# A four-layer decoder trunk on one core: final norm, hidden order, key padding, and the attention front reordered

## The diff under test

Five things are changed. (1) In each feed-forward unit, ScalarE and VectorE take the high and low part of the previous hidden unit ahead of the current one's activation and product, and VectorE splits the unit's down weights ahead of moving the hidden unit. (2) The keys are written once by GpSimd (two sums a tile and not four) and transposed in two blocks and not four; ScalarE copies them into two buffers whose other 64 partitions are zero, and the scores contract over 128 rows. The rows of the attention's output have one buffer and not two. (3) The final norm is made apart for the two token tiles: products with the gain ahead of the norm's factor, the square sum of the second tile in two halves, its scaling shared by ScalarE (left half, stored from ScalarE's queue) and VectorE (right half). (4) The first down weights of the attention are loaded ahead of its second and third input units, and split ahead of the stage: by ScalarE behind the last pieces of the first input unit, by VectorE between the residual and the norm of the second tile. (5) TensorE transposes the second key tile and the first query tile inside the projection of queries, and the splits on ScalarE and VectorE are regrouped around it.

```diff
 def rope_writes(n):
-    return 4 * n if n <= 2 else 8 + 2 * (n - 2)
+    return 2 * n
+def q_chunk(half, t):
+    return (2 * half + t) % 3
...
# SyncE, attention
+                    load_out(o, s, 0)
                     for q in (1, 2):
                         load_in(u + q, s, ATTN_COLS[q])
-                    load_out(o, s, 0)
                     load_out(o + 1, s, UNIT)
...
# GpSimd
-                if n < 2:
-                    dst = kd_tok[:, n, :].rearrange("p (h c e d) -> p c h e d", h=heads, c=2, e=2)
-                    dsts = [dst[:, 0], dst[:, 1]]
-                else:
-                    dsts = [q_tok[:, n % 2, :].rearrange("p (h e d) -> p h e d", h=heads, e=2)]
-                for to in dsts:
-                    pool.tensor_tensor(to[:, :, 0, :], a[:, :, 0, :], b[:, :, 1, :], ALU.subtract).then_inc(rope_out, 1)
-                    pool.tensor_tensor(to[:, :, 1, :], a[:, :, 1, :], b[:, :, 0, :], ALU.add).then_inc(rope_out, 1)
+                tok = k_tok[:, n, :] if n < 2 else q_tok[:, n % 2, :]
+                to = tok.rearrange("p (h e d) -> p h e d", h=heads, e=2)
+                pool.tensor_tensor(to[:, :, 0, :], a[:, :, 0, :], b[:, :, 1, :], ALU.subtract).then_inc(rope_out, 1)
+                pool.tensor_tensor(to[:, :, 1, :], a[:, :, 1, :], b[:, :, 0, :], ALU.add).then_inc(rope_out, 1)
...
# ScalarE, feed-forward
                     def middle(j, par):
+                        hidden_hi(f, j - 1, (c + par + 1) % 2)
                         silu(c + j, u + j, 0)
-                        hidden_hi(f, j - 1, (c + par + 1) % 2)
...
                     if next_u:
                         split_in(next_u, next_u % 2, (1, 2, 3))
+                    if next_u and STAGES[s + 1] == ATTN:
+                        split_out(OUT_BASE[s + 1], OUT_BASE[s + 1] % 2)
...
# ScalarE, attention
-                        to = kT[:, :, t * P:(t + 1) * P] if n < 2 else \
-                            qT[:, HALF * (n // 2 - 1):HALF * (n // 2), t * P:(t + 1) * P]
-                        act.activation(to, tp4[t], ACT.Copy).then_inc(qkT_ready, 1)
+                        if n >= 2:
+                            act.activation(qT[:, q_chunk(n // 2 - 1, t), :, :], tp4[t], ACT.Copy).then_inc(qkT_ready, 1)
+                            return
+                        for to in range(2):
+                            for of in range(2):
+                                last = act.activation(kT[to][to * HD:(to + 1) * HD, of::2, t * P:(t + 1) * P],
+                                                      tp4[t][of * HD:(of + 1) * HD, 0:2, :], ACT.Copy)
+                        last.then_inc(qkT_ready, 1)
...
                     qk_out(0)
+                    split_out(o + 1, (o + 1) % 2, (0,))
                     qk_out(1)
-                    split_out(o, o % 2)
                     qk_out(2)
                     act.activation(warm[:, :], minus_half[:, :], ACT.Exp)
+                    split_out(o + 1, (o + 1) % 2, (1,))
                     qk_out(3)
                     exps(0)
-                    split_out(o + 1, (o + 1) % 2, (0,))
...
# ScalarE, end
+            squares(last, 0)
+            act.wait_ge(rstd_ready, 2 * last + 1)
+            act.wait_ge(xg_ready, 1)
+            act.activation(fin[:, 0, :], fin[:, 0, :], ACT.Copy, scale=rstd[:, 2 * last:2 * last + 1]).then_inc(fin_first, 1)
+            for half in range(2):
+                part = slice(half * W, (half + 1) * W)
+                act.wait_ge(x_ready, 4 * (last - 1) + 2 + half + 1)
+                act.activation(gated[:, part], x[:, 1, part], ACT.Square, scale=1.0 / math.sqrt(D),
+                               accum_out=fin_sq[:, half:half + 1]).then_inc(fin_sq_ready, 1)
+            act.wait_ge(fin_rstd_ready, 1)
+            act.activation(fin[:, 1, 0:W], fin[:, 1, 0:W], ACT.Copy,
+                           scale=rstd[:, 2 * last + 1:2 * last + 2]).then_inc(fin_left, 1)
+            act.dma_start(out[0, P:2 * P, 0:W], fin[:, 1, 0:W]).then_inc(stored, 16)
...
# VectorE, feed-forward
                     def middle(j, par):
+                        hidden_lo(c + j - 1, (c + par + 1) % 2)
                         hidden(c + j, 0, (hT_moved, (NJ - 1) * f + j))
-                        hidden_lo(c + j - 1, (c + par + 1) % 2)
                         split_in(u + j + 1, (u + par + 1) % 2, (0, 1, 2))
                         hidden(c + j, 1)
                         split_in(u + j + 1, (u + par + 1) % 2, (3,))
+                        split_out(o + j, (o + par) % 2)
                         move_hidden(c + j)
-                        split_out(o + j, (o + par) % 2)
...
# VectorE, attention
                     rope_products(1)
-                    split_in(u + 2, (u + 2) % 2, range(PIECES))
+                    split_in(u + 2, (u + 2) % 2, (0, 1, 2))
                     rope_products(2)
-                    split_out(o, o % 2)
+                    split_in(u + 2, (u + 2) % 2, (3,))
+                    split_out(o + 1, (o + 1) % 2, (0,))
                     rope_products(3)
...
# VectorE, between stages
+                        if t == 1 and STAGES[s + 1] == ATTN:
+                            split_out(OUT_BASE[s + 1], OUT_BASE[s + 1] % 2)
                         norm_lo(m + 1, t)
...
# VectorE, end (of both halves of a tile before, of the right half of the second tile after)
-                    dve.scalar_tensor_tensor(out=fin[:, t, part], in0=x[:, t, part], scalar=rstd[:, i:i + 1],
-                                             in1=g_fin[:, part], op0=ALU.mult, op1=ALU.mult).then_inc(fin_ready, 1)
+            dve.tensor_tensor(fin[:, 0, :], x[:, 0, :], g_fin, ALU.mult).then_inc(xg_ready, 1)
+            residual(last, 1, 0.5, (0,))
+            dve.tensor_tensor(fin[:, 1, 0:W], x[:, 1, 0:W], g_fin[:, 0:W], ALU.mult).then_inc(xg_ready, 1)
+            residual(last, 1, 0.5, (1,))
+            dve.scalar_tensor_tensor(out=fin[:, 1, W:D], in0=x[:, 1, W:D], scalar=rstd_last,
+                                     in1=g_fin[:, W:D], op0=ALU.mult, op1=ALU.mult).then_inc(fin_right, 1)
...
# TensorE, attention
-                                             qT[ps, h // 2, t * P:(t + 1) * P], kT[ps, h // 4, 0:keys],
+                                             qT[:, q_chunk(h // 8, t), h % 8 // 2, :], kT[h % 2][:, h // 4, 0:keys],
...
                     queries(1, 0)
                     transpose_qk(0)
-                    queries(1, 1)
+                    queries(1, 1, range(0, HALF))
                     transpose_qk(1)
+                    queries(1, 1, range(HALF, HALF + 2))
                     transpose_qk(2)
-                    queries(2, 0, range(0, 2))
+                    queries(1, 1, range(HALF + 2, KD))
                     score(0)
                     score(1)
-                    queries(2, 0, range(2, 4))
+                    queries(2, 0, range(0, HALF + 1))
                     transpose_qk(3)
-                    queries(2, 0, range(4, KD))
+                    queries(2, 0, range(HALF + 1, KD))
```

More of the change, by code:

```diff
@@ L160, in build @@
         rstd = sb("rstd", [P, 2 * 7])
+        fin_sq = sb("fin_sq", [P, 3])
         minus_half = sb("minus_half", [P, 1])
@@ L184, in build @@
         q_tok = scratch[:, 0:1024].rearrange("p (t n) -> p t n", t=NT)
[L185 to L189, removed]
+        k_tok = scratch[:, 1024:1536].rearrange("p (t n) -> p t n", t=NT)
+        o_tok = scratch[:, 1024:1536]
+        v_tok = scratch[:, 1536:2048].rearrange("p (t n) -> p t n", t=NT)
+        qT = scratch[:, 2048:3584].rearrange("p (c h n) -> p c h n", c=3, h=HALF)
+        kT_both = scratch[:, 3584:5632]
+        kT = [scratch[:, 3584:4608].rearrange("p (h n) -> p h n", h=NKV),
+              scratch[:, 4608:5632].rearrange("p (h n) -> p h n", h=NKV)]
         pT = scratch[:, 5632:6656].rearrange("p (s n) -> p s n", s=2)
@@ L255, in build @@
         pads_ready = sem("pads_ready")
+        k_pads_ready = sem("k_pads_ready")
         c_ready = sem("c_ready")
@@ L283, in build @@
         o_ps_T = sem("o_ps_T")
-        fin_ready = sem("fin_ready")
+        xg_ready = sem("xg_ready")
+        fin_sq_ready = sem("fin_sq_ready")
+        fin_eps_ready = sem("fin_eps_ready")
+        fin_rstd_ready = sem("fin_rstd_ready")
+        fin_first = sem("fin_first")
+        fin_left = sem("fin_left")
+        fin_right = sem("fin_right")
         stored = sem("stored")
@@ L369, in _ @@
                     sp.dma_start(g_fin, ln_final.partition_broadcast(P)).then_inc(g_fin_landed, 16)
-            sp.wait_ge(fin_ready, 2)
+            sp.wait_ge(fin_first, 1)
             sp.dma_start(out[0, 0:P, :], fin[:, 0, :]).then_inc(stored, 16)
[L373 to L376, removed]
+            sp.wait_ge(fin_right, 1)
+            sp.dma_start(out[0, P:2 * P, W:D], fin[:, 1, W:D]).then_inc(stored, 16)
             sp.wait_ge(stored, 16 * (NT + 1))
@@ L402, in rope_sums @@
                     pool.wait_ge(qk_ps, n - 1)
-                if n < 2:
```

(114 more changed lines are left out.)

## What the kernel has to compute

```python
# layer i; mixer 0 is the convolution, mixer 1 the attention
x = x + 0.5 * swiglu(rmsnorm(x, ln_ff1[i]), w_ff1_in[i], w_ff1_out[i])
x = x + mixer[i % 2](rmsnorm(x, ln_mix[i]))
x = x + 0.5 * swiglu(rmsnorm(x, ln_ff2[i]), w_ff2_in[i], w_ff2_out[i])
# at the end: rmsnorm(x, ln_final)

def swiglu(x, w_in, w_out):
    gate, up = jnp.split(x @ w_in, 2, axis=-1)
    return (jax.nn.silu(gate) * up) @ w_out

# attention: 16 query heads, 4 key/value heads of 64, window 128, rotary, one sink per head
s = einsum(q, k) / sqrt(64)                      # masked to the window
p = softmax(concat([s, sink]))[..., :-1]
y = einsum(p, v).reshape(B, S, 1024) @ w_o
```

## Where the time went without the edit

| what | value |
|---|---|
| median of 3 runs | 932.0 us |
| the profiled execution: its time, its span | 934.83 us, 933.0 us |
| TensorE busy | 921.5 us (99%) |
| VectorE, ScalarE, GpSimd busy | 732.5, 439.0, 29.6 us |
| stretch 646 to 745 us (around the attention): TensorE busy of 99.0 us | 97.48 us |
| stretch 745 to 925.9 us (the last feed-forward): TensorE busy of 180.9 us | 180.44 us |
| from TensorE's last pass to the end | 7.1 us |
| L808, moves of the hidden units: VectorE, 640 of them, mean | 193.4 us, 302 ns |
| L736 and L743, low parts of weights: VectorE, mean | 1226 and 1222 ns |
| L1210, transposes of token rows: TensorE, 72 of them | 10.3 us |
| granted TensorE clock | 0.998 |

### Its profile

How to read it: one execution, slowest core, us unless ns; L and a number is a source line. 1 busy time by engine, 2 the same in 40 slices (tenths; PEclk the granted TensorE clock), 3 DMA queues, 4 the chain that set the end, 5 groups by cost and what they waited for, 6 DMA issues and landing times.

```text
span 933.0 us, 12953 instructions
## 1 busy us (share of the span) xinstructions
PE 921.5 (99%) x4192; PEld 756.9 (81%) x4192; DVE 732.5 (79%) x1288; ACT 439.0 (47%) x615; POOL 29.6 (3%) x55
## 2 busy tenths in 40 slices
PE   9999999999999999999999999999999999999996
PEld 6888888888888888888888888888878878888885
DVE  6988788768657988888889888786676689888884
ACT  6453544456444534445364353544565473444432
POOL 1000000000000000000000000000411000000000
PEclk9999999999999999999999999999999999999999
DMA  8775665447634665656458565664350187565622
GB/s 283 221 221 181 201 202 180 158 160 269 225 126 145 206 202 180 222 172 202 144 170 253 169 201 181 200 201 136 136 181 14 42 278 231 183 221 179 199 91 72
DMA packets 122101, 168.83 MB, mean 181 GB/s; under 512 B 8588, under 2 KB 98772, under 8 KB 122068
## 3 DMA queue, kind: packets, MB, share of 16 engines
q1 hardware_dynamic: 121936, 168.35, 56.3%
q10 hardware_dynamic: 132, 0.04, 0.0%
HBM read 167.31 MB, written 1.05 MB: 180 GB/s over the span
## 4 chain that ended last, share of the span: by engine, by line
PE 88%; DVE 5%; DMA 2%; issue 2%; POOL 1%; ACT 1%; SPq 0%; DVEq 0%; POOLq 0%; ACTq 0%
PE acc L1160 28%; PE proj L1144 18%; PE proj L1145 18%; PE proj L1146 18%; DVE scratch L808 2%; DMA raw_out<-in_w_ff_out 1%; DVE in_lo L736 1%; PE tp L1197 1%; DVE out_lo L743 1%; PE proj L1221 1%; POOL scratch L409 1%; PE tp L1210 1%; DMA raw_in<-in_w_ff_in 1%; PE proj L1363 1%; PE acc L1389 1%
## 5 line engine op out<-in xcount | busy, mean ns | idle before, releaser
L1144 PE MATMUL proj<-in_hi,xT_hi 128*128 128x512 f32 x840 | 329.1, 392 | 0.4 <-issue 0.4
L1146 PE MATMUL proj<-in_hi,xT_lo 128*128 128x512 f32 x840 | 327.1, 389 | 0.0
L1145 PE MATMUL proj<-in_lo,xT_hi 128*128 128x512 f32 x840 | 326.8, 389 | 0.0
L736 DVE TENSOR_TENSOR in_lo<-raw_in,in_hi 128x1024 fp32r<-128x1024 f32 x208 | 246.2, 1226 | 37.2 <-ACT in_hi L439 37.1
L439 ACT ACTIVATE in_hi<-raw_in 128x1024 fp32r<-128x1024 f32 x208 | 208.7, 1050 | 13.7 <-PE proj L1146 5.8
L483 ACT ACTIVATE gated<-proj,rstd 128x256 f32<-128x256 f32 x88 | 41.6, 473 | 338.6 <-PE proj L1146 338.5
L808 DVE STREAM_TRANSPOSE scratch<-gated 32x128 f32<-32x128 f32 x640 | 193.4, 302 | 8.3
L1144 PEld LDWEIGHTS proj<-in_hi,xT_hi 128*128 128x128 f32 x840 | 157.7, 188 | 34.8 <-issue 2.4
L1146 PEld LDWEIGHTS proj<-in_hi,xT_lo 128*128 128x128 f32 x840 | 157.7, 188 | 33.1
L1145 PEld LDWEIGHTS proj<-in_lo,xT_hi 128*128 128x128 f32 x840 | 157.7, 188 | 32.2 <-issue 0.2
L743 DVE TENSOR_TENSOR out_lo<-raw_out,out_hi 128x1024 fp32r<-128x1024 f32 x96 | 113.8, 1222 | 14.0 <-ACT out_hi L447 12.8
(11 more groups left out here) (115 smaller groups left out, 491.9 us busy)
## 6 DMA issues: line engine op xcount, KB each, us to landing
raw_in<-in_w_ff_in SPq DMA_DIRECT2D x344, 256.0 KB, 5.5
raw_out<-in_w_ff_out SPq DMA_DIRECT2D x88, 512.0 KB, 4.2
raw_in<-in_conv_w_in SPq DMA_DIRECT2D x24, 512.0 KB
raw_in<-in_attn_w_qkv SPq DMA_DIRECT2D x12, 512.0 KB
raw_out<-in_conv_w_out SPq DMA_DIRECT2D x8, 512.0 KB, 5.6
raw_out<-in_attn_w_o SPq DMA_DIRECT2D x8, 512.0 KB, 4.0
scratch<-in_w_ff_in SPq DMA_DIRECT2D x8, 256.0 KB
x<-in_x SPq DMA_DIRECT2D x2, 512.0 KB, 4.8
```

The costliest lines, as they stand in the source:

```text
L736: dve.tensor_tensor(in_lo[:, slot, 2 * q:2 * q + 2, :], raw[:, 2 * q:2 * q + 2, :], in_hi[:, slot, 2 * q:2 * q + 2, :].bitcast(F32), ALU.s ...
L1144: pe.matmul(proj[t][:, :], x_hi, in_hi[:, slot, k, :], start=(k == 0), stop=False)
L1145: pe.matmul(proj[t][:, :], x_hi, in_lo[:, slot, k, :], start=False, stop=False)
L1146: last = pe.matmul(proj[t][:, :], x_lo, in_hi[:, slot, k, :], start=False, stop=(k == KD - 1))
```

## Forecast, written ahead of the run

TensorE was taken to bound the kernel, busy 921.5 of 933.0 us, so only its waits and its end could shrink. Terms 0.9 + 0.4 + 0.4 + 0.5 + 1.2 = 3.4 us took 932.0 to 928.6 us, range 926.4 to 930.7.

## Measured

Run time went down by 0.54%.

The changed kernel takes 926.86 us (median of 5 runs, 926.67 to 927.37), against 932.15 us before in the same runs: 5.3 us less, a ratio of 0.9946 (95% interval 0.9935 to 0.9957).

What follows compares the result with a forecast made beforehand.

Steps and rivals of the forecast that it cites:

- The scores over 128 instead of 64 rows: Attention score passes on TensorE: contracting over 128 instead of 64 rows was counted as equal, so no gain or loss.
- 0.9 us from the earlier split of down weights: Three feed-forward ends with a successor: splitting down weights ahead of the hidden moves removes all 0.9 us of TensorE's wait.
- 0.4 from the earlier low part: Before L1160: making the hidden unit's low part ahead of the next product takes 0.4 of the 0.5 us wait.
- 0.4 us of the waits: Attention front: of 1.3 us of TensorE's waits on ScalarE and GpSimd, 0.3 to 0.5 us is gained.
- 0.5 for four transposes: Attention front on TensorE: four transposes fewer, 0.14 us each, give 0.5 us.
- GpSimd's first query sum: Attention front: first queries' sums meet two VectorE splits, take 1.23 us or little more, end about 1 us late.
- Behind TensorE's end: Final norm after TensorE's last pass: 0.5 and 0.7 us saved, so 1.2 of the 7.1 us there.
- the half square: Final norm: the square of a whole row becomes that of a half, saving 0.5 us.
- the shared scaling: Final norm: one of two final VectorE passes goes to ScalarE, saving 0.7 us.
- The slower outcome, about 934 us: Attention: query sums blocked at 2.51 us each and first down-weight split pushing the first value projection; slower had chance 0.03.

## Review

### Why the prediction was right, and which of its terms were not

The main cause of the 5.3 us is the contraction of the scores over 128 rows with zero-padded keys. With that alone put back to 64 rows the kernel took 930.17 us instead of 926.86. The order inside the feed-forward units is worth 1.4 us (928.23 with it put back), the order of the attention front 1.5 us (928.37), and the final norm about nothing (926.28). That sums to 3.3 + 1.4 + 1.5 - 0.6 = 5.6 us, against 5.3 measured, with an interval of about 1 us either way on each. The forecast of 928.6 us, 926.4 to 930.7, held the time and the direction, but in part by luck: its sum of 3.4 us left out the 3.3 us of the scores, and held 1.2 us for the end of the kernel that did not come.

- **The scores over 128 instead of 64 rows were counted as equal. This is the step that failed.** The forecast gave no price to this operand and looked for gains in TensorE's waits; the loss was not among them. Around a group of 64-row passes before, the weight loads start only with their passes, with 0.17 and 0.33 us idle ahead of them, and each of eight groups of 256 columns costs 0.39 us more (from one group's transposes to the next, the beat, 3.92 against 3.53 us). With the 64 rows put back, in the otherwise changed kernel, the beat and both gaps came back unchanged. The Trainium skill, "TensorEngine Tiling (Array Packing)", section "Key Properties", says that a change of the tiling mode, not only of the tile, drains TensorE. The traces of the short groups agree: the gaps of 0.17 and 0.33 us stand where passes of 64 and 128 rows meet, and go when all have 128; that it is a drain they do not show. By that sentence the forecast would have had a term here; the size comes from the rows alone. The one stretch of 16 passes of 128 columns that can be compared gained nothing: ahead of it the gap was 0.37 us, but 16 passes of 64 rows take 1.63 us where 16 of 128 rows take 1.78, with no listed gap behind them, and with the down passes ahead it took 3.21 us before and 3.26 after. So by these rows the cost lies at the border between row counts; the passes of 64 rows are no slower, and a long stretch of them makes up for its borders.

- **The feed-forward ends: 0.9 us from the earlier split of down weights, 0.4 from the earlier low part. Right in sum, 1.3 against 1.4, but not term by term.** With the order put back the last down weights landed late again, ScalarE stood 1.44 us for them at the first end, and TensorE waited for the product before the last transpose. The three ends alone make 1.4 us (0.70, 0.35 and 0.36), so the forecast's 0.9, the sum of the waits, was too small: the stages are longer by more than TensorE's listed waits. The 0.4 us at the start of the last stage did not return with the order. The early low part is 0.4 us earlier there, but TensorE waited for it only in the trace before, where the stage's weights landed later.

- **The attention front: 0.4 us of the waits and 0.5 for four transposes.** The two traces give 0.5 us in all (33.78 to 33.24 us from the stage's first projection to the first transposes of probabilities), which is within what the new front varies by: 33.17 us with the final norm and 33.87 us with the order of the feed-forward units put back. So neither term is shown. GpSimd's first query sum did run beside a VectorE split, as forecast (1.64 us, forecast 1.23 or a little more; the second 0.72), and TensorE waited 1.3 us for it. But this wait is not the only limit. With the order of the feed-forward units put back, both sums were undisturbed (0.74 and 0.75 us), and TensorE waited 1.2 us for ScalarE's copy of the first queries. The forecast missed that work of ScalarE: padding made the copy of a key tile grow from 0.58 to 1.55 us, and two of them stand ahead of the queries' copy. With padded keys and the old order of the front the split of the first down weights (2.00 us) stands there too, TensorE waits 2.2 us, the stretch takes 34.40 us and the kernel 928.37 us. So the reordered front is worth 1.5 us beside padded keys, by these rows mostly because this split no longer stands there (it was not moved alone); that it shortens what was there before is not shown.

- **Behind TensorE's end: 1.2 us forecast, nothing measurable found.** Of the 0.5 us for the half square 0.2 came (the last scaling starts at 920.34 instead of 920.54 us, from the same start of the last residual), and the shared scaling gave its 0.7: VectorE ends 0.86 us earlier. But both last stores then leave within 0.03 us of each other and take 2.6 and 2.8 us to land instead of 2.0, so the span ends 0.1 us earlier. The measured time lies 2.45 to 2.55 us over the span in the five runs of the changed kernel and 1.97 to 2.04 in the six with the old norm, which takes the rest. Why it does is open; a kernel with both stores on one queue was not tried. The forecast stopped at the last engine instruction and left the stores out of its sum.

- **The slower outcome, about 934 us,** needed both query sums at 2.51 us and the split of the first down weights, ahead of the second norm, in the way of the first value projection. The sums took 1.64 and 0.72 us, and none of TensorE's listed waits was on the norm's parts.

### What to carry to other kernels

Look for matmuls of another row count among full ones: the busy share of TensorE hides what they cost, and the beat from one repeated instruction to the next shows it. Padding the contraction with zeros paid here, where such groups are short and many (eight of four passes); count what the padding adds on the engine that writes it, and what stands behind it there. At the end of a kernel, take the stores into the sum: work that ends earlier only to send two stores at once may end at the same time.

### What the runs showed of the hardware

- Groups of four 64-row passes of 256 columns among 128-row passes cost 0.39 us each more than with 128 rows; a stretch of 16 passes of 128 columns cost no more (1.63 us behind a gap of 0.37, against 1.78 us with 128 rows; 3.21 against 3.26 us with the passes ahead).
- Two stores of 256 KB, issued 0.03 us apart on two queues, landed in 2.6 and 2.8 us; issued in turn on one queue, in 2.0 (median of the two).
- The first TensorE passes ran at half rate for longer in one execution than in another (eight transposes in 1.97 or 1.09 us, two passes behind them in 2.08 or 1.10 us), while the granted clock reads 1.00 in both; the first down projection came 2.1 us later.
